# Value products of two attention branches with stationary values and moving transposed probabilities

## The chip, the cores and the metric

The kernel runs on one core of one Trainium2 chip. The metric is device microseconds for one launch, of which lower is better. Before the change three runs took 1655.0 to 1657.88 us, with a median of 1657.7 us.

## The reference

Two decoder layers over 512 tokens of width 1024. Each layer normalises x to h, projects h once, and feeds three attention branches in parallel: A, forgetting attention (8 heads of 64); B, native sparse attention (8 query heads on 2 groups of keys and values, with three maps per head: compressed, selected, sliding window); C, differential attention (4 heads, values of 128).

```
s = where(causal, q @ k.T * scale + c_q - c_k, NEG)      # A; c is the cumulative log forget gate
ya = softmax(s) @ v                                       # per head, 512 x 512 by 512 x 64
yb = g0 * (softmax(s_cmp) @ v_cmp) + g1 * (softmax(s_sel) @ v_sel) + g2 * (softmax(s_win) @ v_win)
merged = sigmoid(ma) * (ya*silu(za) @ wa) + sigmoid(mb) * (yb*silu(zb) @ wb) + sigmoid(mc) * (yc*silu(zc) @ wc)
x = x + merged @ w_out
x = x + sigmoid(x @ w_ple_gate) * (p @ w_ple)
```

With 512 tokens and these sizes the selected and the window maps both cover the whole causal triangle. After two layers a last RMSNorm closes the trunk. All inputs and outputs are f32.

## The kernel before, in words

**Dense products.** Every weight tile is split into a rounded high part and a remainder, both float32r; three products (high by high, low by high, high by low) are summed in PSUM. A dense tile is up to 8 groups of three 128x512 matmuls (L760 to L762). ScalarE writes the high half of the weights (L1015), VectorE the low half (L1203), two tiles ahead.

**Units.** A layer has 12 units, four for each branch, two heads in each. A unit walks four query blocks i = 0 to 3 of 128 rows; block i sees (i+1) key blocks of 128. For each map and block: S computes both heads' scores into the two banks S0 and S1 (L885 to L892), VectorE takes the row maximum (L1359), ScalarE the exponential with the row sum (L1107), T transposes the probabilities block by block on TensorE (L904) into one of two banks T0 and T1, a copy moves them to pT (L620 on VectorE, L618 on ScalarE for odd maps of B), and V multiplies (L926): the transposed probabilities are stationary, the values of 64 columns move, in plain f32, where each matmul is two instructions. The rows of a map are queries in the result, so N (L1404 to L1415) scales by the reciprocal sum and, in B, by the gate, and adds the three maps; Y (L943) transposes the four blocks of the unit back to features by tokens, and multiplies them by the gate path z.

**Order.** `make_schedule` writes one list of items for a layer, and each engine's program is that list with the items that concern it. Time in it goes by ticks, one for each row (map, block, head). S comes at every even tick, T one tick after its row (two in C), V a tick after its T, and the dense groups of the unit's stage are dealt out between the parts of a tick. In a B unit there are 16 ticks and 48 to 56 dense groups, in an A unit 8 ticks and 40 to 56. Every engine runs its part strictly in that order, so a wait holds up all that stands behind it on its engine. After the 12 units come 16 tiles of the third branch's merge, 8 of the output projection and 16 of the embedding gate.

**DMA.** All transfers go out on SyncE's queue: a weight tile into one of four raw buffers as soon as the tile four before it has been split; at the end of the units the embedding p (L698), then the tiles of the merge.

Of the kernel before, what the change touches and what calls it, by code (L numbers as in the profile page):

```python
# [32 lines left out]
P = 128  # L33
# [30 lines left out]
def dense_tiles():  # L64
# [3 lines left out]
    st[0] = [("qa", 1), ("ka", 1), ("za", 0), ("va", 2), ("kcb", 0)]  # L68
    st[1] = [("qa", 2), ("ka", 2), ("w1k", 0), ("ksb", 0), ("w1k", 1), ("za", 1), ("va", 3)]
    st[2] = [("qa", 3), ("w1k", 2), ("ka", 3), ("w1k", 3), ("za", 2), ("vcb", 0)]  # L70
# [51 lines left out]
def make_schedule(NQ):  # L122
# [6 lines left out]
    rows, prob_rows = [], []  # L129
    for u in range(UNITS):  # L130
        for i in range(NQ):
            if branch(u) == "A":
                maps = [("a", 0), ("a", 1)]
            elif branch(u) == "B":
                maps = [("sel", 0), ("sel", 1), ("win", 0), ("win", 1)]
            else:
                maps = [("c", 0), ("c", 1)]
            r0 = len(rows)
            rows += [(u, i, m, h) for m, h in maps]
            if branch(u) == "C":  # L140
                prob_rows.append((u, i, "c", 0, r0 + 1, True))
            else:
                for j, (m, h) in enumerate(maps):
                    prob_rows.append((u, i, m, h, r0 + j, j == len(maps) - 1))
# [44 lines left out]
    for s in range(UNITS):  # L189
# [6 lines left out]
        for j in range(N):  # L196
            parts = []
            if j < len(rs) and j % 2 == 0:
                parts.append(("S", rs[j]))
            if j < len(rs) and branch(s) == "B" and j < 3:  # L200
                parts.append((("cs", "cx", "ct")[j], s))
# [5 lines left out]
            if ti < len(prob_rows):  # L207
                lag = 2 if branch(prob_rows[ti][0]) == "C" else 1
                limit = tick - lag
                while ti < len(prob_rows) and prob_rows[ti][4] <= limit:  # L210
                    parts.append(("T", ti))
                    vq.append((tick + 1, ti))
                    ti += 1
            while late and late[0][0] <= tick:
                parts.append(late.pop(0)[1])
            while vq and vq[0][0] <= tick:
                k = vq.pop(0)[1]
                parts.append(("V", k))
                if prob_rows[k][5]:
                    u, i = prob_rows[k][:2]  # L220
                    parts.append(("N", NQ * u + i))
                    if i == NQ - 1:
                        if branch(u) == "C":
                            late.append((tick + 1, ("MS", u)))
                            newton.append((tick + 1, ("YN", u)))
                            if u < UNITS - 1:
                                late.append((tick + 2, ("Y", u)))
                        else:
                            late.append((tick + 1, ("Y", u)))
# [7 lines left out]
            for m, part in enumerate(parts):  # L237
                items.append(part)
                if part[0] == "N" and branch(part[1] // NQ) == "C":
                    follow.append([1, ("SQ", part[1])])  # L240
                    follow.sort(key=lambda f: f[0])
# [18 lines left out]
    for u in range(8, UNITS):  # L260
        assert where[("SQ", NQ * u + NQ - 1)] < where[("MS", u)], u
    for u in range(1, UNITS):
        z = tiles.index(("z" + branch(u).lower(), u % 4, u))
        assert where[("end", z)] > where[("Y", u - 1)], u
        assert where[("end", z)] < where[("Y", u)], u
        assert where[("Y", u - 1)] < where[("N", NQ * u)], u
    return tiles, rows, prob_rows, items


def hybrid_trunk(nc, x, p, positions, norm_g, w_in, b_forget, cmp_pe_k, cmp_w1_k, cmp_b1_k, cmp_w2_k,  # L270
# [11 lines left out]
    tiles, rows, prob_rows, items = make_schedule(NQ)  # L282
# [8 lines left out]
    pt_act, pt_dve, ysplit, hids = Count(), Count(), Count(), Count()  # L291
    for it in items:
# [12 lines left out]
        elif it[0] in ("vt", "gates", "ht", "kcmp", "vcmp", "cs", "ct", "Y"):  # L305
            misc.add(it)
        elif it[0] == "T":
            (pt_act if it[1] % 2 and branch(prob_rows[it[1]][0]) == "B" else pt_dve).add(it[1])
        elif it[0] == "YS":
            ysplit.add(it[1])  # L310
# [19 lines left out]
    first_prob, last_prob = {}, {}  # L330
    for k, (u, i, *_r) in enumerate(prob_rows):
        first_prob.setdefault((u, i), k)
        last_prob[(u, i)] = k


# [38 lines left out]
    with ctx:  # L374
# [13 lines left out]

        xT = sb("xT", [P, NM, S])
        acc = sb("acc", [P, NM, S])  # L390
# [19 lines left out]
        v_ac = sb("v_ac", [P, NQ, 512])  # L410
        v_b = sb("v_b", [P, NQ, 256])
        probs = sb("probs", [P, NP_, S])
        pT = sb("pT", [P, 2, S])
# [8 lines left out]
        flat = v_b[:].rearrange("p i c -> p (i c)").rearrange("p (m c) -> p m c", m=16)  # L422
# [4 lines left out]
        ones = sb("ones", [P, P])  # L427
# [19 lines left out]
        vbd = sb("vbd", [P, P])  # L447
        cs_ = sb("cs_", [P, NQ, 2, C32])
        pc = cs_
        pcT = sb("pcT", [P, 2, P])  # L450
# [3 lines left out]
        coef = sb("coef", [P, 2, 8])  # L454
        y_q = sb("y_q", [P, NQ, P])
        prow = y_q[0:48, 0, :]
        tmp = sb("tmp", [P, 384])
# [5 lines left out]
        b1 = {"w1k": qf[0:2 * C32, 0:HIDDEN], "w1v": pcT[0:2 * C32].rearrange("p g q -> p (g q)")}  # L463
        hth = cs_[0:2 * C32].rearrange("p i h c -> p (i h c)")
        rt = qf
        posi = pT[:, 0, :].bitcast(I32)
# [3 lines left out]
        Tr = [bank("T0"), bank("T1")]  # L470
        Ob = bank("Ob")
# [12 lines left out]
        with nc.Block() as block:  # L484
# [10 lines left out]
            def _(pool):  # L495
# [9 lines left out]
                pool.memset(vbd[:], 0.0).then_inc(i_const, 1)  # L505
# [74 lines left out]
            def _(act):  # L580
# [3 lines left out]
                for m in range(NM):  # L584
# [11 lines left out]
                 "pt_act_s pt_dve_s pe_v dve_norm_o yq_s yqc_s pe_misc dve_misc dve_ysplit act_ys dve_hid act_hid "  # L596
# [7 lines left out]
        def pt_wait(eng, k):  # L604

            if k in pt_act.order:
                eng.wait_ge(M["pt_act_s"], pt_act.after(k))
            else:
                eng.wait_ge(M["pt_dve_s"], pt_dve.after(k))

        def copy_pt(eng, k):

            n = (prob_rows[k][1] + 1) * P
            eng.wait_ge(M["pe_t"], k + 1)
            if k >= 2:
                eng.wait_ge(M["pe_v"], k - 1)
            if k in pt_act.order:
                eng.activation(pT[:, k % 2, 0:n], Tr[k % 2][:, 0:n], ACT.Copy).then_inc(M["pt_act_s"], 1)  # L618
            else:
                eng.tensor_copy(pT[:, k % 2, 0:n], Tr[k % 2][:, 0:n]).then_inc(M["pt_dve_s"], 1)  # L620
# [24 lines left out]
        with nc.Fori(0, DEPTH) as L:  # L645
            with nc.Block() as block:
# [3 lines left out]
                def _(sp):  # L650
# [31 lines left out]
                    for t in range(2, 6):  # L682
                        static_load(t)
                    for it in items:
# [12 lines left out]
                    sp.wait_ge(M["dve_ysplit"], 12)  # L697
                    sp.dma_start(p_tok, p[bass.ds(L, 1)].rearrange("a b (t p) c -> p (a b t) c", p=P)).then_inc(M["p_ld"], 16)  # L698
# [44 lines left out]
                def _(pe):  # L743

                    pe.matmul(Mb[:], ones[:], ssum[:], start=True, stop=True).then_inc(M["pe_norm"], 1)
# [45 lines left out]
                    for it in items:  # L791
# [64 lines left out]
                        elif what == "ct":  # L856
                            misc_free(it)
                            pe.wait_ge(M["cprob_s"], it[1] - 3)
                            for g in range(2):
                                ins = pe.transpose(Mb[:, g * P:(g + 1) * P],  # L860
                                                   pc[:, 2 * g:2 * g + 2].rearrange("p i h c -> p (i h c)"), ident[:])
# [31 lines left out]
                        elif what == "T":  # L893
                            k = it[1]
                            u, i, m, h, r, _ = prob_rows[k]
                            if m == "c":
                                pe.wait_ge(M["dve_comb"], NQ * (u - 8) + i + 1)
                            else:
                                pe.wait_ge(M["act_exp"], r + 1)
                            if k >= 2:  # L900
                                pt_wait(pe, k - 2)
# [685 lines left out]
```

## Time and profile before

| | us |
|---|---|
| median of three runs | 1657.7 |
| profiled execution | 1655.21 |
| its span, first to last instruction | 1653.4 |
| TensorE busy / weight loads / VectorE / ScalarE | 1549.5 / 1231.8 / 932.6 / 627.2 |
| mean granted TensorE clock | 0.985 |

The matmuls are pipelined and the ends of their records are modelled, so the time that a block of matmuls takes from the engine is read from the starts of the instructions after it. The durations below come from the one profiled execution, 2.5 us under the median of the three runs.

### The profile page before, as it was taken

To read this page: it belongs to the slowest core of one execution; us is meant where nothing else is said; L and a number is where in the kernel's file an instruction comes from. 1 tells how busy PE (TensorE), PEld (TensorE's weight loads), DVE (VectorE), ACT (ScalarE), POOL (GpSimd) and SP (SyncE) were. 2 spreads that over 40 slices of the span, in tenths; PEclk is the share of its full clock that TensorE was granted. 3 is DMA by queue.
4 is the path that set the end of the run, shared out by engine and by line. 5 is a ranking of instruction groups with operands and counts; after the bars stand their busy time and mean duration, and the time that the engine had idled before them with its cause. 6 is when DMAs were issued, how large, how long until landed. Compare 5 with 4: busy or idle time off the path is not lost. (4 is left out here: it accounts for less than half of the span.)

```text
span 1653.4 us, 24216 instructions
## 1 busy us (share of the span) xinstructions
PE 1549.5 (94%) x8257; PEld 1231.8 (74%) x8257; DVE 932.6 (56%) x1907; ACT 627.2 (38%) x1479; POOL 93.2 (6%) x94
## 2 busy tenths in 40 slices
PE   3999999999999998999869999999999999899995
PEld 2777778787887776878647777777887877688774
DVE  6555665555547666454345556555555566755543
ACT  3333343333334433343334333333334444334333
POOL 2100000000000000000120000000000000000010
PEclk9999999999999999999969999999999999999998
DMA  4223242222223332332142233222222233233221
GB/s 132 77 64 96 77 109 52 67 62 53 69 64 90 90 83 57 98 113 67 48 114 78 66 99 98 71 60 64 57 66 72 68 90 84 64 96 101 83 82 51
DMA packets 249767, 129.58 MB, mean 78 GB/s; under 512 B 45658, under 2 KB 243892, under 8 KB 249652
## 3 DMA queue, kind: packets, MB, share of 16 engines
q1 hardware_dynamic: 249652, 128.13, 28.9%
q8 instruction: 62, 1.02, 0.3%
q14 instruction: 53, 0.43, 0.1%
HBM read 118.67 MB, written 2.10 MB: 73 GB/s over the span
## 5 line engine op out<-in xcount | busy, mean ns | idle before, releaser
L760 PE MATMUL D<-h_hi,w_hi 128*128 128x512 f32 x1264 | 547.5, 433 | 31.1 <-POOL h_lo L721 19.6
L762 PE MATMUL D<-h_lo,w_hi 128*128 128x512 f32 x1264 | 500.7, 396 | 0.0
L761 PE MATMUL D<-h_hi,w_lo 128*128 128x512 f32 x1264 | 499.0, 395 | 0.0
L1203 DVE TENSOR_TENSOR w_lo<-raw,w_hi 128x512 fp32r<-128x512 f32 (+2 forms) x508 | 298.7, 629 | 352.3 <-ACT w_hi L1015 352.1
L1015 ACT ACTIVATE w_hi<-raw 128x512 fp32r<-128x512 f32 (+2 forms) x508 | 268.4, 577 | 332.8 <-PE D L762 329.2
L760 PEld LDWEIGHTS D<-h_hi,w_hi 128*128 128x128 f32 x1264 | 240.8, 191 | 79.4 <-issue 15.4
L762 PEld LDWEIGHTS D<-h_lo,w_hi 128*128 128x128 f32 x1264 | 240.2, 190 | 54.3
L1107 ACT ACTIVATE probs<-S,nmax 128x128 f32<-128x128 f32 (+3 forms) x256 | 132.7, 523 | 374.8 <-DVE nmax L1359 374.8
L761 PEld LDWEIGHTS D<-h_hi,w_lo 128*128 128x128 f32 x1264 | 242.3, 192 | 29.9
L1359 DVE TENSOR_REDUCE nmax<-S 128x1 f32<-128x128 f32 (+3 forms) x256 | 113.2, 483 | 77.4 <-PE S L892 77.0
L904 PE MATMUL T<-ident,probs 128*128 128x128 f32 x560 | 98.6, 274 | 21.1 <-DVE probs L1372 15.1
L620 DVE COPY pT<-T 128x128 f32<-128x128 f32 (+3 forms) x160 | 77.7, 486 | 59.7 <-PE T L904 59.0
L904 PEld LDWEIGHTS T<-ident,probs 128*128 128x128 f32 x560 | 71.4, 141 | 49.3 <-DVE probs L1372 21.2
L926 PEld LDWEIGHTS Ob<-v_b,pT 128*128 128x128 f32 x640 | 90.8, 191 | 11.6 <-ACT pT L618 0.7
L729 POOL TENSOR_TENSOR rb<-rs,sinT 128x512 f32<-128x512 f32 x28 | 36.5, 1302 | 1034.0 <-DMA rs<-rx 595.4
L885 PE MATMUL S<-arena 64*128 64x384 f32 (+3 forms) x768 | 93.6, 349 | 0.1
L760 PE MATMUL D<-y_hi,w_hi 128*128 128x512 f32 x224 | 92.1, 411 | 0.0
L885 PEld LDWEIGHTS S<-arena 64*128 64x128 f32 x768 | 57.0, 185 | 46.6 <-issue 44.3
L762 PE MATMUL D<-y_lo,w_hi 128*128 128x512 f32 x224 | 87.6, 391 | 0.0
L761 PE MATMUL D<-y_hi,w_lo 128*128 128x512 f32 x224 | 87.4, 390 | 0.0
L926 PE MATMUL Ob<-v_b,pT 128*128 128x64 f32 x640 | 85.4, 264 | 0.0
L926 PEld LDWEIGHTS Ob<-v_ac,pT 128*128 128x128 f32 x480 | 69.0, 194 | 7.4
(214 smaller groups left out, 1553.5 us busy)
## 6 DMA issues: line engine op xcount, KB each, us to landing
raw<-in_w_in_dram SPq DMA_DIRECT2D x124, 512.0 KB, 3.9
raw<-in_w_in_dram SPq DMA_DIRECT2D x32, 256.0 KB, 3.5
raw<-in_w_out_dram SPq DMA_DIRECT2D x16, 512.0 KB, 3.5
raw<-in_w_ple_gate_dram SPq DMA_DIRECT2D x16, 512.0 KB, 3.6
rs<-rx SPq DMA_DIRECT2D x80, 64.0 KB, 2.0
raw<-in_cmp_w_k_dram SPq DMA_DIRECT2D x8, 512.0 KB, 3.7
raw<-in_cmp_w_v_dram SPq DMA_DIRECT2D x8, 512.0 KB, 3.7
raw<-in_w_br_a_dram SPq DMA_DIRECT2D x16, 256.0 KB, 2.6
```

The source lines that it names most:

```text
L620: eng.tensor_copy(pT[:, k % 2, 0:n], Tr[k % 2][:, 0:n]).then_inc(M["pt_dve_s"], 1)
L729: pool.tensor_tensor(rb[:], rs[:], sinT[:], ALU.mult).then_inc(M["pool_rot"], 1)
L760: pe.matmul(o, w_hi[:, sl, cs], hi[:, k, :], start=(k == 0), stop=False)
L761: pe.matmul(o, w_lo[:, sl, cs], hi[:, k, :], start=False, stop=False)
L762: ins = pe.matmul(o, w_hi[:, sl, cs], lo[:, k, :], start=False, stop=last)
L885: pe.matmul(Sc[h][:, 0:n], qx[ps, qs], kx[ps, 0:n], start=(step == 0), stop=False)
L904: ins = pe.transpose(Tr[k % 2][:, j * P:(j + 1) * P], src[:, j * P:(j + 1) * P], ident[:])
L926: ins = pe.matmul(Ob[:, oc], pT[:, k % 2, j * P:(j + 1) * P], vs(j), start=(j == 0), stop=(j == i))
L1015: A(w_hi[:, sl, half], raw[:, t % RAW, half], ACT.Copy).then_inc(M["act_hi"], 1)
L1107: A(probs[:, r % NP_, 0:n], Sc[h][:, 0:n], ACT.Exp, bias=nmax[:, r % 8:r % 8 + 1], accum_out=sums[:, u % 2, i, c:c + 1]).then_inc(M["act_e ...
L1203: TT(w_lo[:, sl, half], raw[:, t % RAW, half], f(w_hi[:, sl, half]), ALU.subtract).then_inc(M["dve_lo"], 1)
L1359: RED(nmax[:, r % 8:r % 8 + 1], Sc[r % 2][:, 0:n], AX.X, ALU.max, negate=True).then_inc(M["dve_max"], 1)
```

## The change

In branches A and B the operands of V change places. The values are stationary: 128 columns, of which 64 hold the high part of a head's values and 64 the low part (head 0 has high, low; head 1 low, high). The transposed probabilities move, split into a high and a low part as well, 256 queries at a time (V2, one for a pair of blocks). One PSUM bank for each head collects selected, window and compressed products of a unit, features by tokens. So:

- the scaling by reciprocal sum and gate moves ahead of the transposition, to the probabilities (SC, on VectorE, one tick after S); T comes two ticks after its row;
- the copy out of the transposition's bank becomes two: ScalarE writes the high part, then VectorE subtracts it and writes the low part; and there is one such bank in place of two, since two are now needed for the results;
- N and the transposition in Y go for A and B; in their place ScalarE copies the low half of each head's result (the "fold") and VectorE adds the high half and multiplies by z;
- the values themselves are split by ScalarE and VectorE when they are transposed;
- pT lies over xT, so x is stored to DRAM at the start of a layer and loaded again after the last V; the load goes out ahead of p on SyncE's queue;
- in the first three stages some dense tiles stand in another order.

```diff
+            if 0 < j <= len(rs) and j % 2 and branch(s) != "C":
+                parts.append(("SC", rs[j] - 1))
...
-                lag = 2 if branch(prob_rows[ti][0]) == "C" else 1
-                limit = tick - lag
...
+            while ti < len(prob_rows) and prob_rows[ti][4] <= tick - 2:
+                parts.append(("T", ti))
...
-        Tr = [bank("T0"), bank("T1")]
-        Ob = bank("Ob")
+        Tr = bank("T0")
+        Oh = [bank("O0"), bank("O1")]
...
+                    sp.wait_ge(M["pe_v"], len(prob_rows) - KC)
+                    sp.wait_ge(M["xk_st"], 16)
+                    sp.dma_start(xT[:], x_keep).then_inc(M["xk_ld"], 16)
...
                         elif what == "T":
-                            if k >= 2:
-                                pt_wait(pe, k - 2)
+                            if k:
+                                copied(pe, k - 1)
...
+                        elif what == "V2":
+                            copied(pe, prob_at[(u, 2 * c + 1, m, h)])
+                            for j in range(2 * c + 2):
+                                q0 = max(j - 2 * c, 0) * P
+                                for x_ in range(2):
+                                    ins = pe.matmul(Oh[h][:, 2 * c * P + q0:(2 * c + 2) * P], v, pT[:, h, x_, j, q0:2 * P],
+                            if m == "win":
+                                ins = pe.matmul(Oh[h][:, 2 * c * P:(2 * c + 2) * P], vcmp[:, h, :],
+                                                pcT[:, 2 * c * P:(2 * c + 2) * P], start=False, stop=True)
...
+                            hi_, _, src = pair_block(k)
+                            A(hi_, src, ACT.Copy).then_inc(M["pt_hi_s"], 1)
...
+                        elif what == "SC":
+                            link(dve.reciprocal(pair, sums[:, u % 2, i, c:c + 2]))
+                            if m != "a":
+                                link(TT(pair, pair, gv, ALU.mult))
+                            for h in range(2):
+                                TS(pr, pr, pair[:, h:h + 1], None, ALU.mult).then_inc(M["dve_scale"], 1)
...
+                                dve.wait_ge(M["pt_hi_s"], k + 1)
+                                TT(lo_, src, f(hi_), ALU.subtract).then_inc(M["pt_lo_s"], 1)
```

The next two pieces are TensorE's order in the first B unit, from the scores of the window map's last block on; before, the transposition stands one tick after its scores and waits for the copy two before it, and a result's four instructions of V stand two dense groups further on.

```order
L885 MATMUL S<-arena 128x512 [waits act_exp]
L885 MATMUL S<-arena 128x512 x5
L892 MATMUL S<-maskb,identb 128x128 x2
L760 MATMUL D<-h_hi,w_hi 128x512
L761 MATMUL D<-h_hi,w_lo 128x512
L762 MATMUL D<-h_lo,w_hi 128x512
L904 MATMUL T<-ident,probs 128x128 [waits pt_act_s,act_exp]
L904 MATMUL T<-ident,probs 128x128 x3
```

The copy that T waits for here (`pt_act_s`) is the one before last. The same engine after the change, from a V2 of the selected map (values stationary, second pair of blocks) to the next transposition and the dense group behind it:

```order
L942 MATMUL O<-pT,v_b 128x256 [waits pt_lo_s]
L942 MATMUL O<-pT,v_b 128x256 x5
L942 MATMUL O<-pT,v_b 128x128 x2
L782 MATMUL D<-h_hi,w_hi 128x512
L783 MATMUL D<-h_hi,w_lo 128x512
L784 MATMUL D<-h_lo,w_hi 128x512
L926 MATMUL T<-ident,probs 128x128 [waits pt_lo_s,dve_scale]
L926 MATMUL T<-ident,probs 128x128 x2
L782 MATMUL D<-y_hi,w_hi 128x512 [waits dve_evac,dve_lo]
```

Now T waits for the low part of the transposition just before it and for the scaling; two dense groups stand between this T and the next one, which is the other head's.

ScalarE's order in the same unit, before, at the selected and window scores of block 2 (`probs` is the exponential, `pT` the copy of an odd map, `w_hi` and `th` belong to dense tiles):

```order
L1107 ACTIVATE probs,sums<-S,nmax 128x384 [waits pe_t,dve_max] x2
L618 ACTIVATE pT<-T 128x384 [waits pe_v,pe_t]
L1015 ACTIVATE w_hi<-raw 128x512 [waits pe_dense,raw_ld0]
L1015 ACTIVATE w_hi<-raw 128x512
L1052 ACTIVATE th<-D 128x512 [waits dve_evac,pe_dense]
```

After the change, at the window scores of block 3:

```order
L1134 ACTIVATE probs,sums<-S,nmax 128x512 [waits pe_t,dve_max] x2
L1042 ACTIVATE w_hi<-raw 128x512 [waits pe_dense,raw_ld3]
L1042 ACTIVATE w_hi<-raw 128x512
L1079 ACTIVATE th<-D 128x512 [waits dve_evac,pe_dense]
L1146 ACTIVATE pT<-T 128x3x128 [waits pe_v2,pe_t] x2
```

The copy for the transposition stood ahead of the dense tile's work and now stands behind it, and it is made for both heads here. VectorE's part of the same chain follows it: the row maxima, a tile's `w_lo`, the low part, and then the scaling SC, in this order.

## Rows read from the trace of the kernel before

**Rows 1.** Page, busy time (share) and instructions of each engine.
```profile
PE 1549.5 (94%) x8257; PEld 1231.8 (74%) x8257; DVE 932.6 (56%) x1907; ACT 627.2 (38%) x1479; POOL 93.2 (6%) x94
```

**Rows 2.** Stretches: B's second unit, then A's second from 8 us on.
```profile
306.00:364.40 58.40, 58.40 (x355) 46.59 (x354) 31.73 (x69) 22.00 (x61) 1.29 (x1) 1.00 0.25 58
118.00:122.00 4.00, 2.80 (x11) 2.38 (x12) 1.71 (x5) 1.18 (x5) 0.00 (x0) 0.76 0.00 0
```

**Rows 3.** Waits of TensorE: us in total, times, longest.
```profile
PE T L904 <- DVE probs L1372: 15.1, 12, 2.3
PE T L904 <- ACT probs L1107: 5.9, 4, 1.8
```

**Rows 4.** Groups of TensorE by form: busy us, mean ns, idle before.
```profile
L926 PE MATMUL Ob<-v_b,pT 128*128 128x64 f32 x640 | 85.4, 264 | 0.0
L926 PE MATMUL Ob<-v_ac,pT 128*128 128x64 f32 x320 | 43.9, 269 | 0.0
L931 PE MATMUL Ob<-vbd,pcT 64*128 64x128 f32 x64 | 15.5, 322 | 0.0
L943 PE MATMUL Mb<-ident,y_q 128*128 128x128 f32 x96 | 14.9, 278 | 3.3 <-DVE y_q L1430 1.6 <-DVE y_q L1405 1.6
```

**Rows 5.** Timeline, TensorE, a V of B: start us, duration us, instruction.
```profile
311.56 0.40 PE L762 MATMUL D<-h_lo,w_hi 128*128 128x512 f32 x1
311.79 1.00 PE L926 MATMUL Ob<-v_b,pT 128*128 128x64 f32 x8
312.72 0.49 PE L931 MATMUL Ob<-vbd,pcT 64*128 64x128 f32 x2
...
313.47 0.39 PE L761 MATMUL D<-h_hi,w_lo 128*128 128x512 f32 x1
```

**Rows 6.** Timeline, TensorE, the compression's float32r products with 256 moving columns.
```profile
226.87 0.28 PE L772 MATMUL D<-w_hi,arena 128*64 128x256 f32 x1
226.98 0.28 PE L773 MATMUL D<-w_lo,arena 128*64 128x256 f32 x1
```

**Rows 7.** Timeline, all engines, scores to copies in B's second unit.
```profile
344.40 1.16 ACT L1015 ACTIVATE w_hi<-raw 128x512 fp32r<-128x512 f32 x2
...
345.44 0.60 ACT L1052 ACTIVATE th<-D 128x512 f32<-128x512 f32 x1
...
348.42 0.96 PE L885 MATMUL S<-arena 64*128 64x512 f32 x6
...
349.32 0.28 PE L892 MATMUL S<-maskb,identb 128*128 128x128 bf16 x2
...
349.73 0.40 PE L761 MATMUL D<-h_hi,w_lo 128*128 128x512 f32 x1
...
350.31 1.28 DVE L1359 TENSOR_REDUCE nmax<-S 128x1 f32<-128x512 f32 x2
...
352.37 0.49 ACT L618 ACTIVATE pT<-T 128x384 f32<-128x384 f32 x1
```

**Rows 8.** Groups of VectorE by form: busy us, mean ns.
```profile
L1203 DVE TENSOR_TENSOR w_lo<-raw,w_hi 128x512 fp32r<-128x512 f32 x412 | 267.3, 687 | 325.8 <-ACT w_hi L1015 325.6
L620 DVE COPY pT<-T 128x384 f32<-128x384 f32 x40 | 22.1, 553 | 17.6 <-PE T L904 17.5
L1371 DVE TENSOR_SCALAR probs<-probs,coef 128x384 f32<-128x384 f32 x8 | 3.4, 420 | 0.3
```

**Rows 9.** DMA issues: KB each, median us to landing.
```profile
raw<-in_w_in_dram SPq DMA_DIRECT2D x124, 512.0 KB, 3.9
acc<-in_x_dram SPq DMA_DIRECT2D x2, 1024.0 KB, 6.6
```

**Rows 10.** Timeline, SyncE's queue and ScalarE, end of the first layer's units.
```profile
655.78 0.37 SPq L698 DMA_DIRECT2D y_f<-in_p_dram  x1
656.62 0.38 SPq L659 DMA_DIRECT2D raw<-in_w_in_dram  x1
...
666.28 1.15 ACT L1015 ACTIVATE w_hi<-raw 128x512 fp32r<-128x512 f32 x2 [4.29 <-PE D L762]
```

More of the change, by code:

```diff
@@ L238, in make_schedule @@
                 items.append(part)
-                if part[0] == "N" and branch(part[1] // NQ) == "C":
+                if part[0] == "N":
                     follow.append([1, ("SQ", part[1])])
@@ L265, in make_schedule @@
         assert where[("end", z)] < where[("Y", u)], u
-        assert where[("Y", u - 1)] < where[("N", NQ * u)], u
-    return tiles, rows, prob_rows, items
+        assert u < 9 or where[("Y", u - 1)] < where[("N", NQ * (u - 8))], u
+    for n in range(2, 4):
+        assert where[("vt", tiles.index(("va", n, n - 1)))] > where[("V2", vgroups.index((n - 2, 1, "a", 1)))], n
+    return tiles, rows, prob_rows, vgroups, items
 def hybrid_trunk(nc, x, p, positions, norm_g, w_in, b_forget, cmp_pe_k, cmp_w1_k, cmp_b1_k, cmp_w2_k,
@@ L927, in _ @@
-                            if last and branch(u) == "B":
-                                if i == 0:
-                                    pe.wait_ge(M["dve_misc"], misc.after(("ct", u)))
-                                hs = slice(64 * (i % 2), 64 * (i % 2) + 64)
-                                ins = pe.matmul(Ob[:, 0:P], pcT[hs, i // 2, :], vbd[hs, :], start=True, stop=True)
+                                ins = pe.matmul(Ob[:, 0:P], pTc[:, (k - KC) % 2, j * P:(j + 1) * P],
+                                                vc_tok[:, j, (u - 8) * P:(u - 7) * P], start=(j == 0), stop=(j == i))
@@ L1431, in _ @@
                                ALU.mult).then_inc(M["yqc_s"], 1)
+                        elif what == "Y" and branch(it[1]) != "C":
+                            u = it[1]
+                            yf = y_f[:, y_slot(u), :]
+                            for h in range(2):
+                                ps = slice(HD * h, HD * h + HD)
+                                dve.wait_ge(M["act_fold"], 2 * u + h + 1)
+                                ins = TT(yf[ps], Oh[h][ps, :], yf[ps], ALU.add)
+                            ins.then_inc(M["fold_s"], 1)
+                            dve.wait_ge(M["fold_s"], u + 1)
+                            dve.wait_ge(M["dve_evac"], dve_evac.after(tile_of[("z" + branch(u).lower(), u % 4)]))
+                            STT(yf, yf, 0.5, zs[:], ALU.mult, ALU.mult).then_inc(M["yf_s"], 1)
                         elif what == "Y":
@@ L1509, in _ @@
             def _(pe):
-                pe.matmul(Mb[:], ones[:], ssum[:], start=True, stop=True).then_inc(o_pe, 1)
+                pe.matmul(Mb[:], ones[:].to_broadcast([P, P]), ssum[:], start=True, stop=True).then_inc(o_pe, 1)
                 for m in range(NM):
```

364 lines of the change are left out of this document (218 added, 146 removed).

## Prediction

> **What bounds the kernel now.** I read the page's busy line first: TensorE is busy for 94% of the span, VectorE for 56% and ScalarE for 38% [rows 1]. Then the same by stretches: in a unit of branch B TensorE is busy through all of 58.4 us, at the full clock, while VectorE has 31.7 and ScalarE 22.0 us of work [rows 2]. So the kernel is TensorE's instruction stream; whatever leaves that stream shortens the run by its price, unless a wait comes in its place. Last I read TensorE's waits: for the probabilities it waits 15.1 us in branch C, which the change leaves as it is, and 5.9 us, four times, in branch A [rows 3]. B has no wait of any size: V's groups show 0.0 us of idle time before them [rows 4]. The working is made against the profiled execution, 1655.2 us, which is 2.5 us below the median of the three runs.
>
> **What leaves TensorE.** Prices are taken from start to start. A dense matmul of 512 columns costs 0.23 us (311.56 to 311.79), an instruction of V 0.116 us (eight between 311.79 and 312.72), an instruction of the compressed product 0.26 us (312.72 to 313.47 is 0.75 us, less the 0.23 of the L760 between them, for two) [rows 5].
>
> - V in A and B is 640 + 320 = 960 instructions [rows 4], 111 us. V2 has 12 instructions for each unit, map and head, 24 of these in a layer: 576 in all. A float32r matmul with 256 moving columns is in the trace, in the compression: 0.11 us from start to start [rows 6], with a stationary half as wide. I take V's 0.116, that is 67 us; the bounds are 0.11 (63 us) and the price of a 512-column matmul, 0.23 (132 us). Gain 45 us, by the bounds 48 to -21.
> - The compressed product goes from 64 instructions [rows 4] at 0.26 us to 32 at 0.116: 17 - 4 = 13 us.
> - Y's 64 transpositions of A and B, two thirds of the 96 in [rows 4], go; 16 more come for the transposed compressed probabilities. At 0.11 us each that is 7 - 2 = 5 us. Both ends, 0.11 and 0.155 (14.9 us over 96), leave it at 5 to 7.
> - The four waits of A go, since T comes a tick later and a tick of A holds five dense groups, 3.4 us: 5.9 us [rows 3]. They cost more than that: in the four microseconds after one of them the granted clock averages 0.76, so TensorE ran half of that time at 1.2 GHz [rows 2]. With that, 8 us.
>
> Together 45 + 13 + 5 + 8 = 71 us. The transpositions T, the scores and the dense groups keep their number and price.
>
> The Trainium skill, "TensorE: Matmul & The Clock Gate", section "Back-to-back issue gap", puts a sustained stream of weight load and matmul at about 81 ns for 128 columns and 131 ns for 512. By it V2 would cost an estimated 0.1 us, and the gain would be some 9 us larger. This trace does not show such rates (0.23 us at 512 columns, rows 5), and the measurement decides.
>
> **What the others take on, and where it is late.** In a B unit VectorE gets eight scalings SC (a reciprocal, a product with the gates and two products of at most 0.5 us, 0.42 at 384 columns [rows 8]), eight more low parts of about 0.5 us, the fold, and loses four N: some 9 us more on 31.7, in a unit that should last about 52. ScalarE gets eight copies and the fold, some 5 us on 22. Neither is the bound by its sum. But both stand in one chain, and the chain is what I cost. Before, TensorE went on after a T with a dense group, a V and another T, since there were two banks and only one copy per T. Now the next T, and the V2 of the pair, wait for ScalarE's high part and then VectorE's low part, and between T and that point lie two or three dense groups (1.4 to 2.1 us).
>
> One place step by step, B's scores of block 3, from the start of the scores: the masks end after 1.18 us (348.42 to 349.32 + 0.28); reductions and exponentials take 2.06 us until ScalarE reaches the copy (350.31 to 352.37); ahead of the copy now stand the next weight tile's two high halves and the tanh, 1.64 us (344.40 to 345.44 + 0.60); the copy of three blocks is 0.49 us [rows 7], the subtraction 0.55, as the copy it replaces [rows 8]. That is 5.9 us. TensorE gets there in 1.08 (scores: 348.42 to 349.73, less 0.23 [rows 7]), one group 0.69, V2 0.58 with the compressed product, one group 0.69, T 0.33, two groups 1.37: 4.7 us, and has to load the weights 0.23 us earlier: 4.5. It waits 1.4 us. At the window scores of block 3 the V2 is longer by 0.35 us, but the tanh's tile ends later too; again 1.4 us.
>
> The other places of a unit by the same addition are estimates from the same rows: the V2 behind the window scores of block 2, where VectorE first finishes a low half and a merge product (1.1); the V2 behind the next unit's first scores, where the compressed scores stand in the chain on both engines (1.5); the second T of block 0, behind the compressed probabilities' copies (0.85); the T after it, behind the fold on VectorE (1.1); the first V2 of the window map, where VectorE waits for z's tanh (1.0). That makes 8.4 us for a unit. The third B unit has eight dense groups more and its tile ends elsewhere in the tick; there I count 3.6. Two layers of 3 x 8.4 + 3.6: 58 us. From below the bound is nothing (all hidden, if the engines run ahead); from above it is every one of a unit's 16 T waiting 1.4 us, 22 us for a unit and 179 in all. I take 58, the place by place sum. A's units have about five groups between T and V2, 3.4 us, and I count no wait there; if that cover fails, 16 T of 0.5 us cost 8 us.
>
> **The load of x.** It is 2 MB on SyncE's queue ahead of p and of the merge's fifth tile. A load of 1 MB lands after 6.6 us, one of 512 KB after 3.9 [rows 9]; so two more MB hold the queue for 7 to 13 us. The tile is issued at 656.62 and needed at 666.28, which leaves 9.7 - 3.9 = 5.8 us [rows 10]. It comes 1 to 7 us late in each layer; 2 us, as VectorE and the next tiles make up a part, is 4 us in all, and 2 to 14 by the bounds. The store at the layer's start has several tiles' time and costs nothing; if it held a tile back, it would be the same few microseconds.
>
> Sum: 1655.2 - 71 + 58 + 4 = 1646 us, and 1649 on the scale of the median. I forecast 1647.
>
> **Rivals.**
> 1. The waits in B stay short: ScalarE and VectorE have run ahead where I have them start at the scores, because every wait of TensorE gives them time. For it speaks that both have work for 60 to 80% of the unit only; against it that each step in the chain starts with the scores of the same tick. With a quarter of the waits, 15 us: 1655 - 71 + 15 + 4 = 1603 us.
> 2. The waits in B take more than the change saves. A delayed low part pushes the reductions of the next scores back on VectorE, which stand behind it in the queue, and TensorE's clock falls behind a long wait, as it did in A (0.76 in [rows 2], after a wait of about 2 us). Against it speaks that C's longest waits, 2.3 us [rows 3], are of that length as well and are few. At 13 us for a unit, 104 us, with 1 us of lower clock in each: 1655 - 71 + 104 + 8 + 4 = 1700 us. It decides from 8.4 us for each unit on: 71 - 4 = 67 us over eight units.
> 3. The change does not do what it says on TensorE: a moving operand of 256 float32r columns with a fresh weight load costs as much as one of 512. Against it stand the rows of the compression [rows 6]. With 0.23 us the V2 term loses 65 us: 1646 + 65 = 1711 us.
>
> **How the numbers follow.** I give my forecast 0.5, rival 1 0.2, rival 2 0.25 and rival 3 0.05. The forecast's own range is 1627 to 1672, by a third of the waits either way. No change that can be told is within 0.2%, 1654.4 to 1661.0 us. Of the forecast's half I put 0.32 below that, 0.07 in it and 0.11 above. So faster 0.52, same 0.07 and slower 0.41. The range that leaves out the outer half of rivals 1 and 2 is 1605 to 1697.
>
> **What would show it.** In the profile of the changed kernel V2's instructions start 0.11 to 0.12 us apart (rival 3: 0.2 or more); TensorE's waits are led by T and V2 for the low part of pT, in B's units, with 50 to 70 us in sum (rival 1: below 25, rival 2: over 85, and a granted clock below 1.0 in B's units); a B unit lasts 59 to 61 us, an A unit some 2.5 us less than before, and the last of B's units passes into C without a wait. No tile of the merge waits over 3 us for its raw weights. I am wrong if the waits in B sit at other places than the ones listed, or if TensorE waits there for the scaling rather than for the low part.

## The result and the profile after

The changed kernel takes 1692.0 us (median of four runs, 1686.9 to 1693.5) against 1657.2 us before: a ratio of 1.0205, 95% interval 1.0191 to 1.0219. It is slower by 2%, where 1647 us was forecast.

The page's busy line answers to [rows 1]:

```profile
PE 1516.9 (90%) x7793; PEld 1184.1 (70%) x7793; DVE 1030.0 (61%) x2187; ACT 709.7 (42%) x1667; POOL 94.1 (6%) x94
```

TensorE's busy time fell by 33 us, and yet the span grew from 1653.4 to 1688.8 us. So the loss is idle time, and at a lower clock too: the mean granted clock is 0.975, before 0.985. TensorE's waits, to be held against [rows 3] (us in total, times, longest):

```profile
PE T L926 <- DVE pT L1462: 50.6, 38, 4.3
PE O L942 <- DVE pT L1462: 23.1, 26, 1.8
...
PE T L926 <- DVE probs L1480: 14.9, 14, 2.3
```

L926 is now T, L942 V2 and L1462 the low part of pT on VectorE. Those 73.7 us are new; the last line is branch C's wait, 15.1 us before. The same view of A's four units in layer 1 alone (73.77 to 252.15 us):

```profile
PE T L926 <- DVE pT L1462: 9.1, 5, 4.3
PE O L942 <- DVE pT L1462: 2.8, 3, 1.6
PE D L782 <- DVE zs L1325: 2.6, 1, 2.6
PE D L782 <- ACT rx L1093: 0.8, 1, 0.8
PE Mb L848 <- DVE v_b L1406: 0.7, 1, 0.7
PE Mb L848 <- DVE y_q L1358: 0.5, 1, 0.5
PE D L782 <- ACT y_f L1098: 0.2, 1, 0.2
```

which is 16.7 us; the same stretch of the kernel before (73.60 to 247.81) has 7.7:

```profile
PE T L904 <- ACT probs L1107: 3.0, 2, 1.8
PE D L760 <- DVE arena L1247: 1.4, 1, 1.4
PE D L760 <- ACT rx L1066: 0.9, 1, 0.9
PE D L760 <- DVE zs L1251: 0.9, 1, 0.9
PE Mb L943 <- DVE y_q L1405: 0.8, 1, 0.8
PE Mb L826 <- DVE tmp L1284: 0.7, 1, 0.7
```

B's four units of the changed kernel (252.15 to 503.66), where the kernel before had no wait:

```profile
PE T L926 <- DVE pT L1462: 16.3, 14, 2.9
PE O L942 <- DVE pT L1462: 8.7, 10, 1.8
```

From the first scores of a unit to those of the next, A's four units of layer 1 went from 174.2 to 178.4 us, B's from 239.1 to 251.5, C's first from 42.4 to 42.8, and the stretch from C's last unit to the next layer is 2.9 us longer. In layer 2 it is 4.2, 10.8, 0.4 and nothing. That is the whole difference of 35 us.

The next rows are stretches: the four microseconds behind each of layer 1's four longest waits in A and B, the four behind V2's longest wait in B's last unit (1.77 us), and B's second unit, to be held against [rows 2]. After the stretch and its length come the busy times of PE, PEld, DVE, ACT and POOL with their instructions, then the granted clock, the DMA share and GB/s:

```profile
110.45:114.45 4.00, 4.00 (x12) 3.04 (x12) 1.41 (x3) 0.49 (x1) 0.00 (x0) 0.59 0.01 4
137.74:141.74 4.00, 4.00 (x12) 3.29 (x13) 2.65 (x6) 2.55 (x7) 0.00 (x0) 0.59 0.51 137
231.88:235.88 4.00, 4.00 (x15) 3.21 (x16) 2.24 (x5) 0.00 (x0) 0.00 (x0) 0.66 0.73 170
273.68:277.68 4.00, 4.00 (x12) 3.18 (x13) 1.39 (x7) 1.08 (x5) 0.00 (x0) 0.57 0.02 4
490.93:494.93 4.00, 4.00 (x18) 3.07 (x18) 1.40 (x5) 0.60 (x1) 0.00 (x0) 0.71 0.00 0
317.00:378.50 61.50, 54.55 (x317) 41.44 (x316) 40.20 (x98) 27.49 (x72) 1.28 (x1) 1.00 0.24 57
```

A unit with seven waits of 1.6 us or less keeps a clock of 1.00, while behind the waits of 2.6 us and more TensorE runs at 0.57 to 0.66, so most of that time at 1.2 GHz. The length of the wait does not settle it alone: behind the 1.77 us of the fifth row the clock is 0.71, and behind the same wait in layer 2 (1.81 us) it is 1.00.

The longest wait, in A's first unit, read from the timeline (start, duration, engine, line):

```profile
102.88 0.49 PE L926 MATMUL T<-ident,probs 128*128 128x128 f32 x3
...
103.16 1.29 DVE L1277 TENSOR_TENSOR w_lo<-raw,w_hi 128x512 fp32r<-128x512 f32 x2 [1.44 <-ACT w_hi L1042]
...
104.37 3.00 DVE L1343 TENSOR_TENSOR flat<-D,par 64x248 f32<-64x248 f32 x8
...
107.40 1.06 ACT L1104 ACTIVATE arena<-flat 128x1024 fp32r<-128x1024 f32 x1 [3.75 <-DVE flat L1343]
108.37 0.47 ACT L1146 ACTIVATE pT<-T 128x384 fp32r<-128x384 f32 x1
108.49 1.23 DVE L1349 TENSOR_TENSOR arena<-flat,arena 128x1024 fp32r<-128x1024 f32 x1 [1.12 <-ACT arena L1104]
109.75 0.56 DVE L1462 TENSOR_TENSOR pT<-T,pT 128x384 fp32r<-128x384 f32 x1
...
110.45 0.87 PE L926 MATMUL T<-ident,probs 128*128 128x128 f32 x3 [4.31 <-DVE pT L1462]
```

T is done at 103.4. Its two copies take 0.47 and 0.56 us, but the low part is ready at 110.3: ScalarE stands idle for 3.75 us at the end of the dense tile kcb (L1104, the high part of the tile's sum `flat`), waiting for VectorE's eight additions, with the copy behind it; then VectorE stands idle for 1.12 us, waiting for L1104, with that tile's L1349, the low part of `flat`, ahead of the low part of pT. It is the order that makes the copies late. The second longest wait of a T, in A's second unit, has another step of this kind ahead of its copies, the split of a finished result of A into high (ScalarE, L1200) and low (VectorE, L1548); ScalarE stands 2.72 us in it:

```profile
134.11 0.63 ACT L1200 ACTIVATE y_hi<-y_f 128x512 fp32r<-128x512 f32 x1 [2.72 <-DVE y_f L1538]
...
134.77 0.69 DVE L1548 TENSOR_TENSOR y_lo<-y_f,y_hi 128x512 fp32r<-128x512 f32 x1 [0.70 <-ACT y_hi L1200]
...
137.31 0.28 DVE L1462 TENSOR_TENSOR pT<-T,pT 128x128 fp32r<-128x128 f32 x1
...
137.74 0.66 PE L926 MATMUL T<-ident,probs 128*128 128x128 f32 x2 [2.69 <-DVE pT L1462]
```

The Trainium skill, "TensorE: Matmul & The Clock Gate", section "Architectural detail: the array is 16× 32×32, not 1× 128×128", calls ScalarE's and VectorE's queues strict FIFO (first in, first out). This trace agrees: T is done at 103.4 and ScalarE then stands idle for 3.75 us, and yet L1146 starts only at 108.37, as L1104 ends.

### The profile page after: what moved, and what is told of

Read it like the earlier page. It is cut to its first block and busy times, and to the rows that moved or that the text cites. A ratio compares the mean times of both kernels' runs of the same rounds, so it can differ in the third digit from the quotient of the medians.

```text
span 1688.8 us, 23624 instructions
## 1 busy us (share of the span) xinstructions
PE 1516.9 (90%) x7793; PEld 1184.1 (70%) x7793; DVE 1030.0 (61%) x2187; ACT 709.7 (42%) x1667; POOL 94.1 (6%) x94
## 5 line engine op out<-in xcount | busy, mean ns | idle before, releaser
L782 PEld LDWEIGHTS D<-h_hi,w_hi 128*128 128x128 f32 x1264 | 244.5, 193 | 80.8 <-issue 15.5
L926 PE MATMUL T<-ident,probs 128*128 128x128 f32 x560 | 102.0, 281 | 65.5 <-DVE pT L1462 50.6
L1462 DVE TENSOR_TENSOR pT<-T,pT 128x128 fp32r<-128x128 f32 (+1 forms) x192 | 93.8, 489 | 103.7 <-ACT pT L1146 101.3
L926 PEld LDWEIGHTS T<-ident,probs 128*128 128x128 f32 x560 | 70.2, 143 | 103.9 <-issue 66.1
L1146 ACT ACTIVATE pT<-T 128x128 fp32r<-128x128 f32 (+1 forms) x192 | 83.1, 433 | 131.6 <-PE T L926 131.3
L907 PE MATMUL S<-arena 64*128 64x128 f32 (+3 forms) x768 | 94.2, 350 | 0.1
L942 PEld LDWEIGHTS O<-pT,v_b 128*128 128x128 f32 x384 | 53.2, 189 | 27.7 <-DVE pT L1462 23.8
L1456 DVE TENSOR_SCALAR probs<-probs,coef 128x128 f32<-128x128 f32 (+1 forms) x192 | 68.1, 397 | 3.4
```

The costliest lines, as they stand in the source:

```text
L782: pe.matmul(o, w_hi[:, sl, cs], hi[:, k, :], start=(k == 0), stop=False)
L907: pe.matmul(Sc[h][:, 0:n], qx[ps, qs], kx[ps, 0:n], start=(step == 0), stop=False)
L926: ins = pe.transpose(Tr[:, j * P:(j + 1) * P], src[:, j * P:(j + 1) * P], ident[:])
L1146: A(hi_, src, ACT.Copy).then_inc(M["pt_hi_s"], 1)
L1456: TS(pr, pr, pair[:, h:h + 1], None, ALU.mult).then_inc(M["dve_scale"], 1)
L1462: TT(lo_, src, f(hi_), ALU.subtract).then_inc(M["pt_lo_s"], 1)
```

## Experiments

Two theories stood at first. **Q:** the copies (and what follows them) are late because they stand behind other steps in the two engines' lists. **L:** VectorE simply has too much work in a unit. A third, **S:** one bank and two copies in a row are too long a chain. All ratios are to the kernel before, with 95% intervals; the changed kernel's is 1.0205.

**1. T at the head of the tick.**

```diff
             parts = []
+            while ti < len(prob_rows) and prob_rows[ti][2] != "c" and prob_rows[ti][4] <= tick - 2:
+                parts.append(("T", ti))
...
             if j < len(rs) and j % 2 == 0:
                 parts.append(("S", rs[j]))
...
-            while ti < len(prob_rows) and prob_rows[ti][4] <= tick - 2:
+            while ti < len(prob_rows) and prob_rows[ti][2] == "c" and prob_rows[ti][4] <= tick - 2:
```

> The transposition T of A and B is put at the head of a tick, ahead of the scores, instead of at its end; nothing else changes. Theory Q (the copies of pT are late because they stand behind dense tiles' ends, folds and reductions in the lists of ScalarE and VectorE): with T first, only what the tick before left stands ahead of the copies; TensorE's waits for pT, 73.7 us in the changed kernel, fall below 30 us and the time to 1640 to 1660 us. Rival L (VectorE has too much work in a unit, wherever it stands): waits within 15 us of 73.7, time 1680 to 1700. Rival S (one bank and two copies one after the other are too long for the distance from T to T): the same as L, since the distance from T to T stays a tick.

1675.4 us, ratio 1.0106 [1.0083, 1.0129]. TensorE's waits:

```profile
PE T L932 <- DVE probs L1462: 48.6, 38, 4.5
...
PE T L932 <- DVE pT L1468: 8.2, 8, 1.6
```

The waits for pT went from 73.7 to 8.2 us, as Q said; the time stayed above its range, because T came too early for the scaling (L1462 here) and waited 48.6 us for that. The wait moved one step up the same chain.

**2. The copies ahead in the two lists.** TensorE's order stays.

```diff
+    copies_first = []
+    for it in items:
+        n = len(copies_first)
+        if it[0] == "T" and it[1] < KC:
...
+                n -= 1
+        copies_first.insert(n, it)
...
-                    for it in items:
+                    for it in copies_first:
```

> TensorE's order is that of the changed kernel; only in the lists of ScalarE and VectorE the two copies of a T are moved ahead of the tile end, fold or rotation that stands just before them (at most one tile end). Theory Q: TensorE's waits for pT fall from 73.7 us to 20 to 45 and the time to 1650 to 1675 us; what is left are the places where reductions, exponentials and the scaling stand ahead. Rivals L and S: within 10 us of the changed kernel's 1692 us.

1680.2 us, 1.0125 [1.0108, 1.0142]. The waits for pT fell to 43.7 us, inside Q's range; the time is above it, and 12 us below the changed kernel, a little more than L and S allowed. A's first unit has no wait left and lasts 34.6 instead of 40.6 us, which shows the reading of the first timeline above (the second unit became 4.1 us longer). Elsewhere the waits changed place: V2 now waits 38.2 of those us, and dense tiles wait 19.0 us for ends that now come late (L1332 and the z product), where the changed kernel has 5.2.

**3. No scaling.**

```diff
-                                TS(pr, pr, pair[:, h:h + 1], None, ALU.mult).then_inc(M["dve_scale"], 1)
+                                TS(pr[:, 0:1], pr[:, 0:1], pair[:, h:h + 1], None, ALU.mult).then_inc(M["dve_scale"], 1)
```

> Left out: the scaling of the probabilities, except for one column of each, so VectorE has some 80 us less work in A and B; order and waits stay. Rival L: more than half of TensorE's waits for pT go, time 1640 to 1665 us. Theory Q: only the waits go in which a scaling stands ahead of a low part, 10 to 20 us, time 1672 to 1685.

1690.8 us, 1.0191 [1.0174, 1.0208]. VectorE's busy time fell by 33 us (1030.0 to 997.4; I had expected 80, but a scaling of one column still takes 0.21 us, where 128 to 512 columns took 0.32 to 0.48), and the waits stayed: 49.7 us for T and 23.2 for V2. That speaks against L as far as 33 us can.

**4. The high part alone.**

```diff
-                eng.wait_ge(M["pt_lo_s"], k + 1)
+                eng.wait_ge(M["pt_hi_s"], k + 1)
...
-                                    ins = pe.matmul(Oh[h][:, 2 * c * P + q0:(2 * c + 2) * P], v, pT[:, h, x_, j, q0:2 * P],
+                                    ins = pe.matmul(Oh[h][:, 2 * c * P + q0:(2 * c + 2) * P], v, pT[:, h, 0, j, q0:2 * P],
...
-                                TT(lo_, src, f(hi_), ALU.subtract).then_inc(M["pt_lo_s"], 1)
+                                pass
```

> Left out: the low part of the probabilities (VectorE's subtraction); V2 reads the high part in both of its products, with as many instructions as before, and waits for ScalarE's copy alone. Rival S (the second copy is what makes the chain too long): TensorE's waits for pT fall from 73.7 us below 20, time 1635 to 1655 us. Theory Q: ScalarE's copy is itself late, behind tile ends that wait for VectorE, so 30 to 50 us of waits stay, time 1660 to 1680.

1646.8 us, 0.9916 [0.9889, 0.9942]. The waits, now for ScalarE's copy:

```profile
PE T L926 <- ACT pT L1146: 21.0, 18, 2.9
...
PE O L942 <- ACT pT L1146: 9.3, 19, 1.2
```

30 us stay, at the lower edge of what Q said, but the time lies in the middle of S's range and below Q's. The second step of the chain is worth 45 us, so S has a part in it; without it the change would have gained 0.8%. The edit also takes 85 us of work off VectorE (1030.0 to 944.7), more than run 3 did, so it does not tell S from L.

**5. The kernel before with one bank.**

```diff
-                            if k >= 2:
-                                pt_wait(pe, k - 2)
+                            if k >= 1:
+                                pt_wait(pe, k - 1)
...
-                                ins = pe.transpose(Tr[k % 2][:, j * P:(j + 1) * P], src[:, j * P:(j + 1) * P], ident[:])
+                                ins = pe.transpose(Tr[0][:, j * P:(j + 1) * P], src[:, j * P:(j + 1) * P], ident[:])
```

> The kernel before the change with one bank for the transpositions instead of two: each T waits for the copy of the one just before it. Everything else as before. Theory Q: a T stands a tick behind the last one and its single copy is short, so the one bank alone costs little in the old order: 2 to 12 us, time 1660 to 1670 us. Rival B (the one bank is what the waits come from): 25 us or more, time above 1682 us.

1671.0 us, 1.0095 [1.0075, 1.0114]: 14 us, a little over Q's range and far below B's. With one bank even the old order, one copy for each T, waits:

```profile
PE T L904 <- ACT pT L618: 9.6, 24, 0.9
```

**6. T at the head, three ticks after its row.**

```diff
-    st[3] = [("qb", 0), ("w1v", 0), ("kwb", 0), ("w1v", 1), ("za", 3), ("w1v", 2), ("vsb", 0), ("w1v", 3), ("vwb", 0)]
+    st[3] = [("qb", 0), ("w1v", 0), ("kwb", 0), ("w1v", 1), ("w1v", 2), ("za", 3), ("vsb", 0), ("w1v", 3), ("vwb", 0)]
...
+            while ti < len(prob_rows) and prob_rows[ti][2] != "c" and prob_rows[ti][4] <= tick - 3:
+                parts.append(("T", ti))
...
-            while ti < len(prob_rows) and prob_rows[ti][4] <= tick - 2:
+            while ti < len(prob_rows) and prob_rows[ti][2] == "c" and prob_rows[ti][4] <= tick - 2:
...
+                                if 0 < s <= 8:
+                                    dve.wait_ge(M["yf_s"], s)
```

> T at the head of a tick as in the run with T first, but one tick later (three ticks after its row instead of two); for that the last A unit's z tile stands one tile later and its product waits for the fold before. With T first, TensorE waited 48.6 us for the scaling and 8.2 us for the low part. Theory Q as it now stands (each step of the chain scores, exponentials, scaling, T, copies has to pass what stands ahead of it in two lists; only distance in TensorE's order covers it): with a tick more, both kinds of waits together fall below 25 us and the time to 1635 to 1650 us. Rival P (the two engines hold each other up inside tile ends and folds, whatever the distance): waits of 40 us or more stay, time above 1660 us.

1651.3 us, 0.9966 [0.9951, 0.998]: the whole loss is gone, by order alone. The waits for the scaling are gone, those of T for pT are 36.0 us, between the 25 of Q and the 40 of P, and the time is 1 us above Q's range.

**7. And the split later, x later.**

```diff
-                    items.append(("YS", part[1]))
+                    follow.append([3, ("YS", part[1])])
...
-                    sp.dma_start(xT[:], x_keep).then_inc(M["xk_ld"], 16)
...
+                    sp.dma_start(xT[:], x_keep).then_inc(M["xk_ld"], 16)
                     with sp.Fori(0, NM // 4) as i:
```

> As the run before, and two more edits: the split of a branch A result into high and low (two engines, one waiting for the other) stands three dense groups behind its fold instead of right behind it, and the reload of x is issued after the loads of the merge's tiles instead of ahead of p. The reload has cost 2.9 us, all at the end of the first layer, so 3 us go there; the split away from the fold saves 2 to 6 us in A: 4 to 9 us below the run before. If the reload costs nothing, 0 to 6 us below.

1644.2 us, 0.9932 [0.9912, 0.9952], 7 us below the run before.

**8. And the copies ahead.** The edit of run 2 on top.

> As the run before, and the two copies of a T ahead of the tile end, fold or rotation before them in the lists of ScalarE and VectorE. Theory Q: where a tick of distance already covers the copies, their place in the lists gives little: within 6 us of the run before, either way, since what is moved behind the copies (weight halves, folds) is then late itself. If the copies are still what TensorE waits for, 10 us or more below.

1676.0 us, 1.0116 [1.0097, 1.0134]: 32 us worse than run 7, where I had said 6 either way. What is put behind the copies is itself waited for: A's last unit goes from 47.0 to 55.2 us, and a new wait of 3.1 us in each layer is for the values (`Mb <- DVE v_b`). More precedence is not the way out.

**9. The split of flat later, alone,** on the changed kernel.

```diff
+            if kind in ("kcb", "vcb"):
+                follow.extend([[3, ("fl", t)], [5, ("fm", t)]])
```

(`fl` holds ScalarE's L1104, `fm` VectorE's L1349, taken out of the tile's end.)

> The changed kernel with one edit: at the end of the tiles kcb and vcb the two steps behind VectorE's eight additions (ScalarE's high part of flat, VectorE's low part) stand three and five dense groups later, no longer ahead of the next transposition's copies. The longest wait of the changed kernel (4.3 us, T in A's first unit) has exactly this chain ahead of its copies. Theory Q: the waits of A's first unit fall from 4.5 to 1 to 2 us and in the third unit the 1.8 us of V2 go; with the clock that falls behind them 8 to 14 us in both layers, time 1678 to 1685 us. If the waits in A come from the load of VectorE (which is the same work as before), nothing changes: 1688 to 1694.

1680.8 us, 1.0143 [1.0128, 1.0159], 11 us less, inside the expected range. The waits of A's first unit fell from one of 4.3 to one of 2.0 us, and the unit from 40.6 to 36.9. A's four units are 5.8 us shorter in layer 1 and 3.0 in layer 2; some 3 of the 11 us come from the end of layer 1, which the edit does not touch.

**10. x later, alone,** on the changed kernel: the second edit of run 7.

> The changed kernel with the reload of x issued after the loads of the merge's tiles instead of ahead of p. The prediction put the reload at 4 us (2 to 14). Layer 1's end is 2.9 us longer in the changed kernel than before, layer 2's is not: 1 to 4 us should go, time 1688 to 1691 us. If the reload costs nothing, within 1 us of the changed kernel.

1689.1 us, 1.0187 [1.0173, 1.0201]; that is 2.9 us less, but the interval overlaps the changed kernel's. In the profile the end of layer 1, from the scores of C's last unit on, is as long as with the reload ahead (270.1 us in both), so the 2.9 us there are not the reload's. In run 9, which has the reload where the change put it, the end takes 267.0, and before the change 267.2. The reload costs nothing that shows.

**11. The best order.** Run 7 left these rows, in B's second unit:

```profile
307.65 0.59 ACT L1176 ACTIVATE pcT<-Mb 64x512 fp32r<-64x512 f32 x1 [3.85 <-PE O L954]
...
309.66 0.26 ACT L1153 ACTIVATE pT<-T 128x128 fp32r<-128x128 f32 x1
...
310.81 0.28 DVE L1471 TENSOR_TENSOR pT<-T,pT 128x128 fp32r<-128x128 f32 x1
...
311.24 0.45 PE L933 MATMUL T<-ident,probs 128*128 128x128 f32 x1 [2.98 <-DVE pT L1471]
```

ScalarE stands 3.85 us in the copy of the compressed probabilities, which waits for the last V2 of the unit before, with T's copy (T at 304.84) behind it. So:

```diff
-            if j < len(rs) and branch(s) == "B" and j < 3:
-                parts.append((("cs", "cx", "ct")[j], s))
+            if j < len(rs) and branch(s) == "B" and j in (0, 1, 4):
+                parts.append(({0: "cs", 1: "cx", 4: "ct"}[j], s))
...
+                        if u == 7:
+                            parts.append(("Y", u))
```

with the edits of runs 7 and 9.

> As the run with T at the head three ticks after its row, the later split and the late reload (1644 us), and three edits at the waits that were left in its trace: the compressed probabilities' copy stands two ticks later (ScalarE stood 3.9 us in it, waiting for the unit before's last V2, and T behind it waited 3.1 us in two B units), the last B unit's fold follows its V2 at once (C's first V waited 3.0 us for it), and the split of flat as in the run with that edit alone. Theory Q: the three places give back (2 x 3.1 + 1) + 2.5 + 3 us in each layer, some 12 us, half of it again through the clock: 1624 to 1636 us. If TensorE then waits elsewhere for the same engines, 1640 us or more.

1603.9 us, 0.9677 [0.9664, 0.969]: 3.2% faster than before and 88 us below the changed kernel, by order alone; TensorE's arithmetic is the changed kernel's. B's second unit and the waits of B:

```profile
291.00:344.90 53.90, 53.49 (x319) 41.93 (x318) 39.18 (x99) 27.13 (x73) 1.28 (x1) 1.00 0.27 65
```

```profile
PE T L938 <- DVE pT L1477: 4.5, 8, 1.3
```

VectorE does 39.18 us of work in 53.9 here, a share of 0.73 over the 0.65 of the changed kernel's 61.5 (40.20), and TensorE hardly waits. So theory L falls. Theory S falls as a bound too: the one bank and both copies are still there, and T's waits for pT are 13.5 us in all. The gain over run 7, 40 us, is at least twice what I expected; part of it is the granted clock, which is 1.00 in layer 1's units of B, where run 7 has 0.98, with stretches at the lower level behind its waits of 3 us.

**12. The same without the distance.** T at the end of its tick, two ticks after its row, as in the change; the compressed copy, flat, the split and the reload as in run 11.

> The edits of the 1603.9 us kernel without the distance: T stands where the changed kernel has it (end of the tick, two ticks after its row), V2 a tick behind it; the compressed copy, the split of flat, the split of A's results and the reload stand later, as there. It tells the two halves of theory Q apart. If what matters is the engines standing in a step that waits for the other (compressed copy, flat, split), it comes near 1604: below 1630 us. If what matters is the distance between scores, T and V2, most of the waits of B's units stay (8 to 9 us in each of three units): 1660 to 1680 us.

1674.1 us, 1.0104 [1.0088, 1.0121]. B's waits in layer 1 are nearly those of the changed kernel:

```profile
PE O L945 <- DVE pT L1468: 13.7, 14, 1.9
PE T L929 <- DVE pT L1468: 10.1, 12, 1.1
```

23.8 us against 25.0. So the distance of T from its row (the tick more and the place at the head together) is needed in B, and in A too, whose four units take 172.9 us here and 162.7 in run 11; taking the blocked steps away alone gives 18 us, with the distance 88.

## Why the prediction was wrong

The forecast, 1646 us on the profiled execution's scale, missed the profiled 1690.6 by 45 us. It said faster and the kernel is slower; 1692 us lies inside the widest range given (1605 to 1697) only because that takes in half of rival 2.

- **The work that leaves TensorE: right.** Eight V2 instructions with 256 and 128 columns:

```profile
263.41 0.40 PE L784 MATMUL D<-h_lo,w_hi 128*128 128x512 f32 x1
...
263.65 1.05 PE L942 MATMUL O<-pT,v_ac 128*128 128x256 f32 x8
...
264.53 0.45 PE L782 MATMUL D<-h_hi,w_hi 128*128 128x512 f32 x1
...
264.82 0.40 PE L783 MATMUL D<-h_hi,w_lo 128*128 128x512 f32 x1
```

263.41 to 264.82 is 1.41 us, less two dense matmuls of 0.23 each: 0.95 for eight, 0.119 each where 0.116 was taken. Rival 3 falls. In B's second unit, 58.4 us of work became 61.5 less 8.1 of waits, 53.4: 5.0 us less, where the terms of the sum make 45 x 2/3 / 8 + 13 / 8 + 5 / 16 = 5.7; run 11's 53.9 for the same unit says it again. So the gain was right to about an eighth. VectorE's and ScalarE's work in that unit, 40.2 and 27.5 us, is what was estimated (41 and 27).
- **The waits in B: right, place by place.** Seven were listed with 8.4 us. In the second unit the trace has waits (from start to start, less the dense matmul) at just these and nowhere else above 0.5 us: 1.30 and 1.30 at the second T of block 2 of both maps (1.4 each), 0.86 at the V2 behind the window scores of block 2 (1.1), 1.30 at the V2 behind the first scores (1.5), 0.97 at the second T of block 0 (0.85), 1.60 at the T after it (1.1), 0.80 at the first V2 of the window map (1.0): 8.1 us. The first and the last unit have one longer wait each (3.05 and 1.94 us), the third three short ones; by unit layer 1 has 9.4, 8.1, 2.3 and 9.2 us, together 29, where 3 x 8.4 + 3.6 = 28.8 was said. That the sum agrees so closely is partly luck. B lost about 11 us more than forecast in both layers, but not by its waits: some 5 are the lower clock behind the longer ones (0.99 of B's stretch in either layer), and the rest is the 0.7 us for each unit by which the work gave less.
- **A: wrong.** "A's units have about five groups between T and V2, 3.4 us, and I count no wait there." That step failed. T and V2 wait 11.9 us there in layer 1 for the low part; with all other waits A has 16.7 us, where 7.7 less the 3.0 of T, 4.7, had been counted: 12 us more in a layer, 24 in both. The clock of A's stretch is 0.97, which is some 10 us more in both. By the terms of the sum A's units were to be 25 us shorter in both layers (V 15, transpositions 2.5, the four waits 8) and became 8 longer: some 34 of the 45 us.
- **What the runs showed in A.** I had added up the chain only in B, where the tiles' ends are a weight half and a tanh. In A the ends are long and go back and forth between the two engines: in the first timeline above the low part is ready 6.9 us after T's end, in the second 5.0. A cover of 3.4 us could not have hidden that, and at both places it was less: the T of the other head, which waits there, has its turn 2.8 and 2.5 us after the first one's end. That it is the chain against its cover, and not the arithmetic, the runs show by order alone: A's four units in layer 1 take 178.4 us in the changed kernel, 172.6 with the split of flat moved (run 9), 165.8 with T further from its row (run 6) and 162.7 with both and the split of A's results moved (run 11); the forecast's gain without any wait makes 161.5. The price I gave "if that cover fails", 8 us, took half a microsecond for each T, where the trace has a few waits of 1.3 to 4.3.
- **The clock: the size was off.** I gave it some 2 us, within the 8 of A's four waits. In the changed kernel the falls behind long waits cost, by the mean clock of each stretch, some 10 us in A and 5 in B, both counted above, and at the end of layer 1 TensorE is busy for 3.1 us more with the same 1044 instructions, at 0.93 in place of 0.95. The mean of a whole execution can't be turned into time in this way: the fastest of the changed kernel's four runs, 1686.9 us, has the lowest, 0.967.
- **The reload of x: wrong by its 4 us.** Run 10.
- **Rivals.** Rival 2 (1700 us) had the right side, but not for its reason: B's waits were 8.1, not 13 us, for a regular unit. Its lower clock behind long waits did come, some 5 us in B where it had 8. Rival 1 fell. The two ways of being wrong that I named ("I am wrong if") looked at B alone, and neither came.

What stays open: why the clock fell at the end of layer 1 in the changed kernel (it did so near the merge's start, and not there in run 9); which of run 11's three edits gave how much (the largest gains over run 7 are in B's second and fourth unit, 6.1 and 5.1 us, where the compressed copy was waited for); and what the kernel before would gain by the same moves. It was not run with them; its A has 7.7 us of waits in a layer and its B none.

## What to carry to other kernels

Where engines work strictly in the order of a list, add up a chain at every kind of place it passes, with what stands ahead of each step on each engine; "five groups of cover" is worth nothing if the step behind has to pass a tile's end of over 5 us. A step in which one engine waits for the other holds up all that is behind it on both: put its second half further on, and give each hand-over a tick of distance, rather than more precedence, which only moves the wait. Then a change that looked 2% slower can be 3% faster with the same arithmetic.

## What the runs showed of the hardware

In the changed kernel the granted clock fell behind all eight waits of TensorE of 2.6 us or more in the units of A and B (0.57 to 0.67 in the four microseconds after), and stayed at 1.00 in a unit with seven waits of 0.8 to 1.6 us. Between these the length of a wait does not decide. Behind the longest wait of the last B unit it was 0.71 after 1.77 us in layer 1 and 1.00 after 1.81 us in layer 2. In run 9 it was 1.00 in layer 1 and 0.61 in layer 2 behind a wait of 2.62 us at the same place, a dense tile's for z. In run 6 it was 1.00 and 0.62 behind a wait of 2.46 us of T in A's first unit.

A scaling of one column saves VectorE little: 192 of them, one column in place of 128 to 512, took 33 us less in all, 0.21 us each where they had taken 0.32 to 0.48.
